# Feed-forward and embedding stages of a hybrid encoder layer: product blocks ahead of the sums of squares on TensorE

### What does this kernel compute?

```
hf = rmsnorm(x, norm_ffn_g)
x = x + (jax.nn.silu(hf @ w_gate) * (hf @ w_up)) @ w_down

g = jax.nn.sigmoid(rmsnorm(x, norm_ple_g) @ w_ple_gate)
x = x + g * (p.astype(x.dtype) @ w_ple)
```

### What does the change do?

In the feed-forward stage the sums of squares move from ahead of the blocks `up0` to behind its first three blocks, one behind each. In the embedding stage PE waits for the bank and for `p_rows` first, does the first gate block, two groups of transposes, the second block, two groups, the third block, two groups, then waits for `plo_done` 6, and does the three sums with one short block behind each. The first pass is thus taken out of the loop. ACT and DVE take the work on the turned inputs ahead of the roots and means; DVE's reciprocals stay behind all three means.

```diff
@@ stage_ffn, tensor
-                for rb in range(NRB):
-                    if rb >= 1:
-                        pe.wait_ge(var_done, rb)
-                    pe.matmul(ssum[:, 0:RBN], S.ones[:, :], S.ss[:, rb_cols(rb)], start=True, stop=True)\
-                      .then_inc(sum_done, 1)
                 pe.wait_ge(S.acc_read_v, HEAD + bv0)
                 for n in range(6):
                     up(0, "up0", n)
+                    if n < NRB:
+                        if n >= 1:
+                            pe.wait_ge(var_done, n)
+                        pe.matmul(ssum[:, 0:RBN], S.ones[:, :], S.ss[:, rb_cols(n)], start=True, stop=True)\
+                          .then_inc(sum_done, 1)
@@ stage_ple, tensor
-                for rb in range(NRB):
-                    if rb >= 1:
-                        pe.wait_ge(var_done, rb)
-                    pe.matmul(tp[0][:, 0:RBN], S.ones[:, :], S.ss[:, rb_cols(rb)], start=True, stop=True)\
-                      .then_inc(sum_done, 1)
-
-                pe.wait_ge(var_done, 3)
-                pe.wait_ge(p_in, 32)
-                for m in range(6):
+                def product(i, n):
+                    product_block(S, pe, (u0 + n // 3) % 2, acc[n],
+                                  (S.R0_hi, S.R0_lo) if n < 3 else (p_hi, p_lo), n % 3,
+                                  HEAD + u0 + 2 * i + n // 3 + 1, (S.acc_read_v, HEAD + bv0 + 6 * i + n - 5),
+                                  kts=KT if n < 3 else 2)
+
+                def turn_p(m):
                     if m >= 2:
                         pe.wait_ge(plo_done, m - 1)
                     for r in range(3):
                         last = pe.transpose(tp[m % 2][:, r * P:(r + 1) * P],
                                             pr[:, 3 * (m // 2) + r, (m % 2) * P:(m % 2 + 1) * P], S.ident[:, :])
                     last.then_inc(pt_done, 1)
-                pe.wait_ge(plo_done, 6)
+
                 pe.wait_ge(S.acc_read_v, HEAD + bv0)
-                with pe.Fori(0, N) as i:
+                pe.wait_ge(p_in, 32)
+                for n in range(3):
+                    product(0, n)
+                    turn_p(2 * n)
+                    turn_p(2 * n + 1)
+                for rb in range(NRB):
+                    pe.wait_ge(*((plo_done, 6) if rb == 0 else (var_done, rb)))
+                    pe.matmul(tp[0][:, 0:RBN], S.ones[:, :], S.ss[:, rb_cols(rb)], start=True, stop=True)\
+                      .then_inc(sum_done, 1)
+                    product(0, 3 + rb)
+                with pe.Fori(1, N) as i:
                     for n in range(6):
-                        product_block(S, pe, (u0 + n // 3) % 2, acc[n],
-                                      (S.R0_hi, S.R0_lo) if n < 3 else (p_hi, p_lo), n % 3,
-                                      HEAD + u0 + 2 * i + n // 3 + 1, (S.acc_read_v, HEAD + bv0 + 6 * i + n - 5),
-                                      kts=KT if n < 3 else 2)
+                        product(i, n)
@@ stage_ple, scalar: the six copies into p_hi stand ahead of the three roots
@@ stage_ple, vector: the six low parts p_lo stand ahead of the three means
```

More of the change, by code:

```diff
@@ L2294, in _ @@
                     last.then_inc(pt_done, 1)
-                pe.wait_ge(plo_done, 6)
                 pe.wait_ge(S.acc_read_v, HEAD + bv0)
-                with pe.Fori(0, N) as i:
+                pe.wait_ge(p_in, 32)
[9 more added lines that the diff above has]
+                with pe.Fori(1, N) as i:
                     for n in range(6):
-                        product_block(S, pe, (u0 + n // 3) % 2, acc[n],
-                                      (S.R0_hi, S.R0_lo) if n < 3 else (p_hi, p_lo), n % 3,
-                                      HEAD + u0 + 2 * i + n // 3 + 1, (S.acc_read_v, HEAD + bv0 + 6 * i + n - 5),
-                                      kts=KT if n < 3 else 2)
+                        product(i, n)
             @block.scalar
             def _(act):
+                for m in range(6):
+                    act.wait_ge(pt_done, m + 1)
+                    act.activation(p_hi[:, m % 2, rb_cols(m // 2)], tp[m % 2][:, 0:RBN], ACT.Copy).then_inc(phi_done, 1)
                 for rb in range(NRB):
@@ L2308, in _ @@
                     act.activation(rstd[:, rb_cols(rb)], rstd[:, rb_cols(rb)], ACT.Sqrt).then_inc(root_done, 1)
-                for m in range(6):
-                    act.wait_ge(pt_done, m + 1)
-                    act.activation(p_hi[:, m % 2, rb_cols(m // 2)], tp[m % 2][:, 0:RBN], ACT.Copy).then_inc(phi_done, 1)
                 def body(i, last):
@@ L2327, in _ @@
                 dve.nop().then_inc(mul_done, START)
[L2328 to L2331, removed]
                 for m in range(6):
@@ L2336, in _ @@
                                       ALU.subtract).then_inc(plo_done, 1)
+                for rb in range(NRB):
+                    dve.wait_ge(sum_done, rb + 1)
+                    dve.tensor_scalar(rstd[:, rb_cols(rb)], tp[0][:, 0:RBN], 1.0 / D, EPS, ALU.mult, ALU.add)\
+                       .then_inc(var_done, 1)
                 for rb in range(NRB):
```

### What did one profiled run look like?

One profiled execution on the slowest core, in us unless ns is written; L12 is line 12 of the kernel. 1 busy time (PEld: TensorE's weight loads), 2 busy tenths in 40 slices (PEclk: granted clock), 3 DMA queues, 4 the chain that ended last, 5 costly groups with the idle time before them and its releaser, 6 DMA issues. The chain is left out here.

```text
span 2978.6 us, 48903 instructions
## 1 busy us (share of the span) xinstructions
PE 2799.0 (94%) x17044; PEld 2619.4 (88%) x17044; DVE 1677.7 (56%) x2819; ACT 866.9 (29%) x1531; POOL 335.3 (11%) x327
## 2 busy tenths in 40 slices
PE   6999999998999799999998999999999999999798
PEld 6787787786887799989897999989999999999698
DVE  6757756657677266656565344344444444444645
ACT  4423423323334134333344111221111111111534
POOL 0312212213113010101010000200000000000300
PEclk8999999999999899999998999999999999999899
DMA  5242333344433123332434533331111111111112
GB/s 140 70 89 71 73 75 79 72 64 66 86 73 68 37 38 72 49 70 52 69 53 157 185 136 113 118 115 43 41 38 40 42 42 42 42 42 42 34 35 88
DMA packets 331799, 213.48 MB, mean 72 GB/s; under 512 B 117828, under 2 KB 312216, under 8 KB 331672
## 3 DMA queue, kind: packets, MB, share of 16 engines
q1 hardware_dynamic: 331672, 211.98, 28.9%
HBM read 164.51 MB, written 47.41 MB: 71 GB/s over the span
## 5 line engine op out<-in xcount | busy, mean ns | idle before, releaser
L136 ACT ACTIVATE w_hi<-w_raw 128x1024 fp32r<-128x1024 f32 x171 | 180.5, 1056 | 808.5 <-PE f_acc L159 449.3
L159 PE MATMUL f_acc<-operand_hi,w_hi 128*128 128x384 f32 x1056 | 354.1, 335 | 0.0
L159 PE MATMUL f_acc<-operand_lo,w_hi 128*128 128x384 f32 x1056 | 353.5, 335 | 0.0
L159 PE MATMUL f_acc<-operand_hi,w_lo 128*128 128x384 f32 x1056 | 353.4, 335 | 0.0
L143 DVE TENSOR_TENSOR w_lo<-w_raw,w_hi 128x1024 fp32r<-128x1024 f32 x171 | 211.8, 1239 | 134.4 <-ACT w_hi L136 132.3
L906 POOL TENSOR_TENSOR wgt<-wgt,left 128x128 f32<-128x128 f32 (+3 forms) x224 | 197.9, 886 | 764.3 <-DVE left L884 712.4
L159 PE MATMUL acc<-operand_hi,w_hi 128*128 128x384 f32 x768 | 263.9, 344 | 7.5 <-PEq L209 5.7
L884 DVE TENSOR_TENSOR_SCAN left<-keep,left 128x128 f32<-128x128 f32 (+3 forms) x224 | 269.2, 1205 | 2.4 <-ACT keep L754 1.5
L159 PE MATMUL sacc<-operand_hi,w_hi 128*128 128x384 f32 x768 | 266.1, 347 | 1.4 <-issue 1.2
L159 PE MATMUL sacc<-operand_lo,w_hi 128*128 128x384 f32 x768 | 258.2, 336 | 0.0
L159 PE MATMUL sacc<-operand_hi,w_lo 128*128 128x384 f32 x768 | 258.2, 336 | 0.0
(11 more groups left out here) (339 smaller groups left out, 5718.7 us busy)
## 6 DMA issues: line engine op xcount, KB each, us to landing
w_raw<-in_w_in SPq DMA_DIRECT2D x65, 512.0 KB, 8.4
k_cache<-in_cache_k SPq DMA_DIRECT2D x256, 64.0 KB, 2.1
v_cache<-in_cache_v SPq DMA_DIRECT2D x64, 256.0 KB, 3.4
w_raw<-in_w_gate SPq DMA_DIRECT2D x22, 512.0 KB, 3.7
w_raw<-in_w_up SPq DMA_DIRECT2D x22, 512.0 KB, 3.7
w_raw<-in_w_down SPq DMA_DIRECT2D x22, 512.0 KB, 3.5
s_gate_a<-gate SPq DMA_DIRECT2D x24, 192.0 KB, 2.0
s_o<-o_t SPq DMA_DIRECT2D x8, 576.0 KB, 3.2
```

Source lines behind the costliest of these rows:

```text
L136: act.activation(S.w_hi[u0 % 2][:, :], S.raw[u0 % 2][:, :], ACT.Copy).then_inc(S.hi_done, 1)
L159: last = pe.matmul(acc[:, 0:RBN], w[:, k, :], a[:, k, rows], start=(n == 0), stop=(n == 3 * kts - 1 and more is None))
```

### How long did it take before?

| what | value |
|---|---|
| median of three runs | 2981.11 us (2977.19 to 2981.36) |
| span of the profiled execution, first to last instruction | 2978.6 us |
| instructions | 48903 |
| PE busy | 2799.0 us, 94% |
| PEld busy | 2619.4 us, 88% |
| DVE busy | 1677.7 us, 56% |
| ACT busy | 866.9 us, 29% |
| mean granted TensorE clock | 0.968 |

### What did the forecast say?

PE was taken as the bound, busy 94% of the span, so its idle and low-clock times count. Feed-forward gain -3.75 plus embedding loss +10.3 gave +6.6 us on 2981.1: 2987.7 us, range 2983.5 to 2992.5.

### What happened to the run time?

About level: a run takes 0.28% more time than it did.

The changed kernel took 2984.58 us (median of 17 runs, 2979.81 to 2992.17) against 2976.76 us (17 runs, 2971.00 to 2984.39) for the kernel before, measured together: ratio 1.0028, 95% interval 1.0019 to 1.0038. That is slower by 8.3 us (5.7 to 11.3, the interval times 2976.76). The forecast was 6.6 us slower. The profiled execution of the changed kernel took 2990.68 us, 6.1 us above the median, so its trace is that of one of the longer executions.

The account below looks back on a forecast made before the run.

Parts of the forecast that it names:

- rival (C): Feed-forward: DVE's path runs over the 1.8 us slack, PE waits ahead of `up1`; net up to +10.3; 0.09 with Rival (E).
- Rival (E): Feed-forward entry: first block's instructions issue late, so the gain is small; net about +8 to +10; 0.09 with rival (C).
- Is it kept?: Feed-forward: the later sums leave `w_lo` 1.8 us of slack before `up1`, so 3.75 us reach the stage's end.
- (1): Embedding entry: first product waits for `p_rows`, landing 5.6 us after the second DMA issue; PE steady from 2820.1, not 2814.1.
- (2): Embedding block 1: 4.16 us plus low clock for 4.4 us after restart, 2.2 us lost (1.4 to 3.0).
- (3): Embedding, between blocks: six transposes take 0.7 us at the full clock; block 3 ends at 2836.2.
- (4): Embedding, ahead of sum 1: last two groups, copies and low parts take 2.45 us, PE idle for 1.7 us of it.
- (5, 6): Embedding: sums with short blocks, then PE waits for reciprocals and `w_lo`; resumes 8.1 us later, after 9.7 us idle.
- (7): Embedding, start of pass 2: PE restarts at the low clock after the new wait, 2.2 us again (1.4 to 3.1).
- (A): Embedding, between block 3 and pass 2: a third low-clock stretch, up to +1.7 us more; net +8.5, 2989.6 us; chance 0.13.
- (B): Clock rises early at both embedding restarts and in the feed-forward; net +4.6, 2985.7 us; chance 0.22.
- (D): Embedding, ahead of pass 2: no new wait, reciprocals run beside products; 5.4 us less, 2975.7 us; chance 0.04.

Follow-up runs that it names:

- e3: Changed kernel, but PE waits for the embedding inputs behind its first product block instead of ahead of it: ratio 1.0012, 2980.60 us.
- e5: Changed kernel with embedding reciprocals 2 and 3 made over 8 columns instead of 384: ratio 1.0016, 2981.86 us.
- e6: Changed kernel with the three embedding sums directly behind the first block, wait for inputs still ahead of that block: ratio 0.9981, 2970.06 us.
- e1: Kernel before with only the feed-forward function of the changed kernel: ratio 0.9991, 2973.02 us.
- e4: Changed kernel with 48 unread matmuls on PE ahead of pass 2 of the embedding loop: ratio 1.0025 to the kernel before.
- e7: Changed kernel with the embedding sums directly behind the first block and the wait for inputs behind them too: ratio 0.9971, 2967.01 us.
- e11: Changed kernel with 48 unread matmuls ahead of pass 2 of the embedding loop, measured again: ratio 1.0022 to the kernel before.

### Why was the prediction right?

The forecast was slower, by 6.6 us in its likeliest case and by a new wait in the embedding stage. Both hold, and 8.3 us (5.7 to 11.3) takes in 6.6. The predicted 2987.7 us stood on a median of 2981.11; the kernel before has 2976.76 over more runs, and the changed one 2984.58. From 2976.76 the same +6.6 would give 2983.4. In the two traces the loss is 10.2 us by the ledger, 3.6 more than forecast: 2.3 too much was promised in the feed-forward and 1.4 too little charged in the embedding. The medians lie nearer to the forecast than the traces do, since the trace of the changed kernel is of a long execution, with every clock term at its far end. That 2987.7 came so near to 2984.58 is in part luck: the loss was 1.7 us larger than said, and the base 4.3 us lower.

**Feed-forward, what is gained: right in its make, uncertain in its size.** The gain was put at 3.75 us, 2.3 to 4.3. Products begin at 1958.38, as said. Sum 3 was put at 1974.3 and came at 1975.11, the reciprocals were done at 1983.8 (said 1983.0), `w_lo` at 1986.4 (said 1985.7). All 0.7 to 0.8 late, which is the clock: it rose 6.1 us after the start, the far bound, not 3.75. The slack held and rival (C) didn't come. Rival (E) fell too: PE's wait at the entry is 5.55 us against 5.41.

**Is it kept? This is the step that failed.** It said that the whole gain reaches the end of the stage. Up to the first matmul of the down product (2038.2 against 2041.0) 2.8 us were gained, 2.7 from the ledger's mark, and at the end 1.5, which is outside the stated bounds. What lies between is the issue wait of 3.9 us near the end of the stage, which the prediction knew but gave no clock term. Behind it PE worked 3.4 us at 0.50 before and 6.0 us after, and these 2.6 us cost 1.2. A 1 us stretch of the kernel before, with the rise in it:

```profile
2777.00:2778.00 1.00, 1.00 (x6) 1.00 (x6) 0.32 (x1) 0.67 (x2) 0.26 (x1) 0.93 0.00 0
```

There PE had resumed at 2773.8 and the clock rose at 2777.1. In the changed kernel PE resumed at 2770.9 and it rose at 2776.9. Not the change as such did this: the same feed-forward code took 859.7 us in four traces (changed, e3, e5, e6) and 857.0 to 857.5 in four others (e1, e4, e7, e11), and the order of before took 861.2 and 861.1. In the four short ones PE works 3.4 us at 0.50 near 2773 and the rise at the entry comes 2.8 to 4.0 us after PE's start; in the four long ones it is 6.0 and 6.1 to 6.2 us. The gain of the feed-forward edit in these traces is therefore 1.5 to 4.2 us, by the two rises, and the 3.75 of the forecast lies between. The order of before is known from two traces only, both with the short stretch near 2773; a spread of its own is not shown.

**Embedding, what is lost: 10.3 said, 11.7 in the trace, and 10.7 with only that part.** By steps. (1) Landing: PE began 6.2 us after the first of the two issues; said 6.0 to 6.2. The late wait gave it back in full. (2) The clock rose 6.2 us after PE's start against 4.4: +0.8 us. (3) Six transposes between two blocks took 0.66 us, priced at 0.7. (4) PE's idle time ahead of the first sum was 1.3 instead of 1.7. (5, 6) The reciprocals and `w_lo` stood behind sum 3 as summed, and PE's wait was 9.9 us against 9.7; cutting two reciprocals took 4.7 us off it. PE resumed 40.4 us after the issue, 0.7 later than summed (39.7). (7) The restart was low for 6.2 us, 2.8 lost, against 2.2. These 0.7 and 0.6 are the difference of 1.4 up to roundings. The terms that came from rows of durations were right within half a microsecond each; the clock terms, taken from the middle of a spread, were the ones mis-sized, and in this execution all three lay at its far end. A fourth, near 2773, had been put at nothing.

**Rivals.** (A) didn't come: the clock did not fall between 2824.7 and 2845.2, though PE's work was thin there. (B) has an early rise at both embedding restarts and in the feed-forward; single ones came in other traces (2.8 us in the feed-forward, 3.1 at the embedding's entry with short reciprocals), all three together in none. (D) was out by the order on DVE, and the runs with early sums show what it would have taken: with the reciprocals under blocks 2 and 3 the wait is 0.2 us and the kernel is faster than before.

The estimate made from the Trainium skill, page "TensorE: Matmul & The Clock Gate", section "What's actually happening", about +5 us, took a restart as 0.9 to 2.1 us. The rows show 2.8 us for the three restarts that the sum counts (6.1 to 6.2 us at 0.50). That the number of slow matmuls changes from run to run, as the page says, is borne out: in the same feed-forward code the clock rose 2.8 us after PE's start in one trace (e7, at 1960.9) and 6.1 in another.

### What carries over to other kernels?

A chain of small steps at the entry of a stage can be moved under products only as far as somebody downstream doesn't need its result: here PE did not need the factor, but the reader of its banks did, and the weight split stood behind that reader on the same engine. So follow the moved result to its last consumer, and count how much product work is left between; behind the last sum stood 17.5 us of products before and 1.06 us after, over 7.4 us of reciprocals. When a step is moved ahead of a wait, see what that wait is for: a DMA that was hidden under the old order (5.7 us) stood in the open in the new one, and taking the sums early, the reciprocals under the blocks and that wait late turned a loss of 8 us into a gain of about 9.

### What did the runs show of the hardware?

The time at which the granted clock rises after an idle time is not a property of the code: over restarts of identical instructions at the feed-forward's entry it was 2.8 to 6.2 us, which is up to 1.6 us of time. A restart far behind an edit (here 800 us later) can so add or give back time without any new wait: near 2773 PE worked 3.3 to 6.0 us at 0.50 behind the same issue wait, 1.2 us of time. Filling a 9.9 us wait with unread matmuls kept the clock up in both traces and made the stage 3.2 us shorter, 2.8 of it by the clock. In the trace with both fillers the clock fell 1.5 us after the products had begun at full clock, behind a wait of only 1.8 us; with the embedding filler alone it did not fall behind a wait of the same 1.8 us.
